# A streaming encoder on eight cores: halo output product with 64 instead of 80 matmuls, an order for the passage from conv to layer 1, and VectorE's first conv steps moved behind reads of banks

**Trace summary.** The page is one execution under the profiler, slowest core; times in us unless marked ns, Lnnn a source line. Parts: engine busy times, 40 slices in busy tenths (PEclk is TensorE's granted clock), DMA queues, the critical chain, the costliest instruction groups (busy, mean ns, idle before and its releaser), DMA issues.

```text
span 1301.3 us, 27393 instructions; the slowest of 8 cores (1296.6 to 1301.3 us)
## 1 busy us (share of the span) xinstructions
PE 1259.7 (97%) x8696; PEld 808.3 (62%) x8696; DVE 763.9 (59%) x1230; ACT 581.5 (45%) x1171; POOL 494.0 (38%) x672
## 2 busy tenths in 40 slices
PE   4899999999999999999999999999999999999996
PEld 3666657666766666644544454666666666666663
DVE  4777534555545445468788777655464545455766
ACT  6885544334333356642222235833333333334654
POOL 3626545433443221235555416542354334510000
PEclk9999999999999999999999999999999999999999
DMA  8752455344442621334433524762434263412222
GB/s 245 230 192 64 130 174 192 122 158 146 123 134 93 191 48 34 71 110 139 150 125 127 177 71 104 195 178 70 146 122 155 67 205 122 159 58 89 82 82 114
DMA packets 101065, 168.94 MB, mean 130 GB/s; under 512 B 43400, under 2 KB 68744, under 8 KB 100928
## 3 DMA queue, kind: packets, MB, share of 16 engines
q1 hardware_dynamic: 100928, 167.18, 41.6%
HBM read 122.21 MB, written 35.48 MB: 121 GB/s over the span
## 4 chain that ended last, share of the span: by engine, by line
PE 92%; DVE 3%; ACT 2%; issue 2%; DMA 0%; POOL 0%; DVEq 0%; ACTq 0%; SPq 0%; POOLq 0%
PE ps L1029 34%; PE ps L1051 28%; PE ps L1125 13%; PE ps L1064 5%; PE ps L1076 5%; PE ps L1136 4%; PE ps L1001 1%; DVE X L1356 1%; PE ps L980 1%; ACT junk L1149 1%; PE ps L1014 1%; PE ps L1089 0%; DMA X<-xin 0%; DVE yb L1378 0%; DVE yb L1381 0%
## 5 line engine op out<-in xcount | busy, mean ns | idle before, releaser
L1338 DVE TENSOR_TENSOR X<-ps,X 128x512 f32<-128x512 f32 x441 | 304.3, 691 | 356.5 <-PE ps L1051 356.3
L1029 PE MATMUL ps<-hT,ring 128*128 128x256 bf16 (+1 forms) x4032 | 484.2, 273 | 0.1
L1029 PEld LDWEIGHTS ps<-hT,ring 128*128 128x128 bf16 x4032 | 395.1, 98 | 100.8 <-issue 1.1
L1051 PE MATMUL ps<-ring,aT 128*128 128x512 bf16 x1764 | 422.0, 379 | 5.3 <-DVE X L1338 4.7
L1194 ACT ACTIVATE relu<-ps 128x512 f32<-128x512 f32 (+2 forms) x320 | 177.6, 555 | 441.1 <-PE ps L1029 416.0
L1051 PEld LDWEIGHTS ps<-ring,aT 128*128 128x128 bf16 x1764 | 172.1, 98 | 162.5 <-issue 8.5
L1492 POOL TENSOR_SCALAR ring<-stage,gcolsb 128x256 bf16<-128x256 f32 x320 | 156.8, 509 | 254.4 <-DMA stage<-wst 136.5
L1205 ACT ACTIVATE aT<-relu 128x512 bf16<-128x512 f32 (+2 forms) x320 | 188.0, 588 | 34.5 <-PE ps L1076 5.4
L1125 PE MATMUL ps<-hT,ring 128*128 128x512 bf16 (+2 forms) x960 | 193.3, 358 | 0.1
L1356 DVE TENSOR_TENSOR X<-ps,X 128x512 f32<-128x512 f32 x216 | 138.0, 684 | 44.9 <-PE ps L1076 40.2
L1125 PEld LDWEIGHTS ps<-hT,ring 128*128 128x128 bf16 x960 | 93.6, 98 | 95.6 <-issue 1.9
(11 more groups left out here) (82 smaller groups left out, 806.4 us busy)
## 6 DMA issues: line engine op xcount, KB each, us to landing
stage<-wst SPq DMA_DIRECT2D x152, 512.0 KB, 5.2
wmix<-outb SPq DMA_DIRECT2D x28, 896.0 KB, 4.9
ring<-wmix SPq DMA_DIRECT2D x49, 512.0 KB, 4.9
X<-xin SPq DMA_DIRECT2D x18, 512.0 KB, 9.2
y<-yo SPq DMA_DIRECT2D x18, 512.0 KB, 2.7
X<-wst SPq DMA_DIRECT2D x8, 512.0 KB, 9.1
wpf<-w_pool SPq DMA_DIRECT2D x2, 512.0 KB, 10.0
hT<-hb SPq DMA_TRANSPOSE x37, 3.1
```

The source lines that it names most:

```text
L1029: mm = e.matmul(bank(kb)[:, 256 * x:256 * x + n], w_sup_of(ci, fb // 2)[:, d, (fb % 2) * 128:(fb % 2) * 128 + 128], hT[:, d, c0:c0 + n], s ...
L1051: mm = e.matmul(bank(kb), sup_operand(it, m)[:, k, :], w_mix_of(ci, m)[:, k, :], start=opens_bank(s) and k == 0, stop=k == 3, skip_group_c ...
L1338: e.tensor_tensor(out=x, in0=bank(kb), in1=x, op=ALU.add).then_inc(dve_ps, 1)
```

**Old kernel.**

- time, median of 3 runs: 1303.86 us (1301.66 to 1304.6)
- profiled execution, its own time: 1302.83 us
- its span, slowest core: 1301.3 us (cores 1296.6 to 1301.3)
- TensorE matmul busy: 1259.7 us, 97%
- VectorE busy: 763.9 us, 59%
- ScalarE busy: 581.5 us, 45%
- GpSimd busy: 494.0 us, 38%
- chain that ended last: TensorE 92%, VectorE 3%, ScalarE 2%, issue 2%

**Task.**

```python
def trunk(x, ...):
    for i in range(2):
        h = rmsnorm(x, norm_mix[i])
        dx = pool_mixer(h, ...) if i == 0 else conv_mixer(h, ...)
        x = x + dx
        x = x + sqrelu_mlp(rmsnorm(x, norm_mlp[i]), w_up[i], w_down[i])
    return rmsnorm(x, norm_final), ...

def conv_mixer(h, hist, w_conv_in, conv_w, w_conv_out):
    b, c, v = jnp.split(h @ w_conv_in, 3, axis=-1)
    uf = jnp.concatenate([hist, c * v], axis=1)
    y = sum(conv_w[k] * uf[:, k:k + L] for k in range(3))
    return (b * y) @ w_conv_out, uf[:, -2:]

def sqrelu_mlp(h, w_up, w_down):
    a = jax.nn.relu(h @ w_up)
    return (a * a) @ w_down
```

**Patch.** The halo product of a sup chunk keeps the parts by B11, by B21 and by T1 and B22 in twelve column pairs of a bank, where before each of eight output pairs accumulated all of its terms; VectorE then adds B11's part to both halves of halo_T and the other parts after that. In VectorE's order the first conv group's two steps are put behind the reads of products T1 and T4 of the group before. `merged` gets an order for eight steps followed by "cout".

```diff
@@ merged
     if len(a) == 8 and b and b[0][0] == "product":
         upto = [0, 0, 1, 3, 3, 5, 7, 7]
+    if len(a) == 8 and b and b[0][0] == "cout":
+        upto = [0, 0, 0, 4, 7, 10, 13, 16]
@@ lanes
+    it = ITS.index((FIRST_CONV, SAMPLE))
+    for jj, m in ((0, T1), (1, T4)):
+        out["dve"].remove(("cin", it, jj))
+        out["dve"].insert(out["dve"].index(("product", it - 1, m)) + 1, ("cin", it, jj))
     return out
@@ program_pe, down_halo of a sup chunk
-                for d in range(8):
+                for d in range(12):
                     cols = slice((d % 4) * 128, (d % 4) * 128 + 128)
-                    terms = [(m, k, fb) for m, fb in (((B11, 0), (B21, 4)) if d < 4 else ((B11, 0), (T1, 0), (B22, 4)))
+                    terms = [(m, k, fb) for m, fb in (((B11, 0),), ((B21, 4),), ((T1, 0), (B22, 4)))[d // 4]
                              for k in range(4)]
@@ program_dve, down_halo
-                else:
+                elif CHUNKS[ITS[s[1]][0]][0] == "mlp":
                     e.wait_ge(dve_ps, due("dv", halos[halos.index(s) - 1]))
                     e.tensor_tensor(out=halo_T, in0=bank(kb)[:, 0:16], in1=halo_T, op=ALU.add).then_inc(dve_ps, 1)
+                else:
+                    n = 2 * (halos.index(s) - 2)
+                    e.wait_ge(dve_ps, due("dv", halos[halos.index(s) - 1]))
+                    for half in range(2):
+                        e.tensor_tensor(out=halo_T[:, 8 * half:8 * half + 8], in0=bank(kb)[:, 0:8],
+                                        in1=halo_T[:, 8 * half:8 * half + 8], op=ALU.add).then_inc(dve_hl, 1)
+                    e.wait_ge(dve_hl, n + 2)
+                    e.tensor_tensor(out=halo_T, in0=bank(kb)[:, 8:24], in1=halo_T, op=ALU.add).then_inc(dve_ps, 1)
```

More of the change, by code:

```diff
@@ L746, in build_program @@
     dve_sum, pool_pf, out_mix = sem("dve_sum"), sem("pool_pf"), sem("out_mix")
+    dve_hl = sem("dve_hl")
     in_slot = [sem(f"in_slot{x}") for x in range(NSLOT)]
```

**Estimate beforehand.** TensorE was taken to set the time (97% of the span, 92% of the chain that ended last). The sum was 1303.86 - 0.85 (halo product) - 1.3 (conv steps) = 1301.7 us, range 1299.6 to 1303.9.

**Outcome.** New time over old: 0.9972, so close to no change.

The changed kernel takes 1300.39 us, the median of 8 runs, against 1304.44 us for 8 runs of the kernel before; the ratio is 0.9972 with a 95% interval of 0.9963 to 0.9981, or 3.65 us less (2.5 to 4.8 us). The forecast was 1301.7 us and nearly no change.

A forecast was written before the change was run, and what follows sets the result against it.

The forecast's parts named there:

- The halo product: Three chunks' halo groups: sixteen fewer matmuls save 1.2 us, the third chunk's wait returns 0.35 us; net gain 0.85 us.
- nearly no change: Whole kernel: 1301.7 us, 0.17% less; chance 0.56 for within 0.2%, against 0.38 faster and 0.06 slower.
- The conv steps: First conv group: bank reads ahead of VectorE's conv steps gain about 1.3 of 2.40 us of TensorE waits.
- The late second conv step: After the first conv group: its delay should hide behind 24 matmuls; if it held TensorE 3.31 us, 1306.3 us.
- Up products first: Conv to layer 1 passage, TensorE wait 3.31 us: order needs eight up steps, four come; never taken, nothing changes.
- three places: Halo product, first conv steps, conv to layer 1 passage: the change is worth only what TensorE's stream loses there.

**Why the prediction was right in its mechanisms and too cautious in its sum.**

**The main cause.** TensorE's stream got shorter by 2.65 us in stretches which the traces of all eight cores show: the passage through the first conv group by 1.76 us (14.03 to 12.27 us from the first matmul of that group to the next group's), two halo products by 0.41 us each, the third by 0.07 us. With VectorE's order changed alone the kernel took 1303.14 us, ratio 0.9989, and had the shorter passage; with the halo product changed alone it took 1303.49 us, ratio 0.9994, and had the shorter groups. Most of the measured 3.65 us is this.

**The halo product: right.** It was forecast at 0.85 us, from 27 ns for each of sixteen fewer matmuls and 0.35 us given back in the third group. Measured are 0.88 us and a third wait of 0.94 instead of 0.60 us.

**The conv steps: right in mechanism, mis-sized.** A group's seven products share banks, and the third, the fifth and the last each wait until VectorE has read a bank. The forecast was that VectorE, reading banks ahead of its conv steps, lets the third and the last product start early, and that the fifth then has to wait; it gained 1.3 us out of 2.40 us of listed waits. The gain is 1.76 us. Two errors add up. The loss was larger than its idle column: seven products of 0.86 us and two runs of 24 matmuls of 2.64 us make 11.3 us, and the passage took 14.03, so 2.7 us were lost; TensorE's row ends in a modelled time, and start to start counts what that hides. The Trainium skill, "Perfetto Trace Analysis", section "Summary: the profiler window per engine type", says that TensorE's reported end is estimated; the trace agrees, since a row of twelve matmuls lasts 2.75 us where they run freely and the next group starts 2.59 us after it began. And the waits that remain were put at 0.95 us for the fifth product and 0.1 us for the last; from start to start they are 0.48 and 0.25 us, and the third product, which was to start almost at once, still stands 0.25 us. That these add up to 12.27 - 11.3 = 1.0 us, near the 1.1 us that the forecast left, is luck: one term was twice too large and two were too small.

What the forecast did not see is that the old order also let a late transfer through to TensorE. VectorE's conv step waits for ScalarE, and ScalarE for a transfer of the conv's history; on 5 of 16 cores with the old order it came late enough to lengthen the passage, to between 14.16 and 17.49 us in place of 14.03, the longest in part at a lower granted clock. That is 0.35 us on the mean of the 16. With both steps moved it took 12.27 us on all 32 cores, also where ScalarE had stood 4.24 us until the transfer landed.

**The late second conv step: right.** The forecast was that its delay is hidden behind 24 matmuls of the next group. Its last multiplication ended at 569.04 (568.62 + 0.42), and the output projection that needs it started at 570.47 without a listed wait. That the two moves belong together was not foreseen: with only the first step moved the kernel took 1309.07 us, since ScalarE reached its part of the second step late and TensorE stood 5.50 us.

**Up products first: right.** The forecast was that the new order for the passage from conv to layer 1 is never used. It asks for eight up steps, layer 1's first group has four, and the wait there is 3.24 us after and 3.31 before. The changed kernel without that order has the same instruction order on every engine.

**The step that failed is that the change is worth only what it takes out of TensorE's stream at three places (halo product, first conv steps, passage to layer 1), and with it the conclusion "nearly no change".** 1300.39 us lies within the range of 1299.6 to 1303.9, but the outcome held likeliest, within 0.2% at 0.56, did not come: the kernel is 0.28% faster. The forecast took 2.15 us off, the stretches lost 2.65 us, and the time fell by 3.65 us (2.5 to 4.8). The interval alone would allow the 2.65 us; a second measurement of the same instructions does not, with a ratio of 0.9959, or 5.35 us (3.65 to 7.0).

One part of the rest is shown. At the very end VectorE paused 0.47 us between two neighbouring sums, on every kernel with the old length of its program, and TensorE's waits there came to 2.4 us; with nine more instructions, whether from the new halo product or from nine idle writes, the two sums follow each other and the waits are 2.0 us. That is 0.38 us. The pause has not vanished: if VectorE's waits for semaphores are counted as records too, it stands between the 2,619th and the 2,620th of them, 0.40 to 0.42 us (most of the 0.47 us), in all eight kernels and on all 64 cores, and nine more records put it where VectorE is still busy with a read. The packets that carry instructions fit: one of 8192 bytes starts close to it on every core (0.63 us behind the pause on core 3 of the kernel before), and others of this size start 128 and 256 records earlier, on every core of every kernel. So the pause goes with the edge of a block of instructions; why this edge holds VectorE up so long is not shown. The Trainium skill, "Runtime: NRT & Kernel Launch", section "Instruction fetch mechanics", says that engines take their instructions in blocks of 256 and that crossing from one to the next is mostly hidden. The trace agrees that most are hidden: in the kernel before, this is the only place at which VectorE's timeline lists an idle time over 0.2 us ended by VectorE itself. But VectorE's packets have 8192 bytes and come 128 records apart, half of the Trainium skill's 256, and the measurement decides.

A second part is TensorE's granted clock. It falls from 2.4 to 1.2 GHz on some cores behind the third halo group and at the passage to layer 1. In the changed kernel a core on which it fell at the halo group took 96.44 us from that group to the first conv group, the one on which it didn't 94.78: a fall costs 1.66 us. The counts point both ways. At the passage to layer 1 the clock's loss, added up over slices of 2 us, was 1.60 us on the mean of 16 cores with the old order of the conv steps and 1.09 us on 32 cores with both steps moved. Behind the halo group it fell on 17 of 24 cores with 80 matmuls and on 35 of 40 with 64. These are single executions, and the place differs from one to the next. The mean clock over all the executions counted agrees as far as it can: times the span of 1300 us, a mean clock higher by 0.0005 is 0.65 us.

| | mean of the cores' spans, against before on the same chip | shown in stretches | from the mean clock |
|---|---|---|---|
| VectorE's order changed alone | -2.0 us | -1.76 | 0.9943 to 0.9947, -0.5 |
| halo product changed alone | -1.5 us | -0.88 - 0.38 | 0.9943 to 0.9942, +0.1 |
| VectorE's order and nine idle writes | -3.2 us | -1.76 - 0.38 | 0.9947 to 0.9953, -0.8 |
| the whole change, second measurement (without the order that is never used) | -4.6 us | -2.65 - 0.38 | 0.9942 to 0.9948, -0.8 |

The last column is worked out as the difference of clocks times 1300 us, an estimate. The rows close within 0.8 us; the late transfer, 0.35 us on the mean of 16 cores, is not among the stretches. What remains of the whole change, and why the clock was higher, stay open.

**What to carry to other kernels.**

Put an engine's short reads, for which the bottleneck waits, ahead of its long chains: a late transfer behind such a chain then no longer reaches the bottleneck either. Then ask which third engine stands between two chains: here moving the first of two steps alone cost 4.5 us, moving the second alone gained 1.1, and moving both gained 1.8. Count a loss from start to start against the undisturbed pitch, not by the idle column. Read a branch's condition against the lengths that it really gets: an order for eight steps does nothing where four come.

**What was not expected of the hardware.**

Nine instructions that do nothing useful moved a 0.4 us pause of VectorE, 1,200 us later, to a place where it costs nothing, and took 0.38 us off TensorE's waits; the kernel with them took 1300.96 us, the one without 1303.14 us, and of that difference only the 0.38 us is shown to be theirs. A difference of some tenths of a microsecond between two kernels can thus come from the length of an engine's program. And each fall of TensorE's granted clock costs about 1.7 us on the core where it happens, and the time is that of the slowest of eight cores: one fall is nearly as large as the 1.76 us that the reordering gains.
